# A decoder trunk on eight Trainium2 cores: the gates' projection in fp32, four pieces of the contraction side by side on TensorE

## The chip, the cores and the metric

The kernel runs on all 8 cores of one Trainium2 chip (two dies of four cores). The metric is the device time of the slowest core, in microseconds. Each core computes the 128 output rows of one block of the sequence; the cores do not talk to each other. Core c gets the first c + 1 blocks of the sequence, shifted so that they end at the last of eight blocks and padded with zeros ahead, so that all cores run the same program.

## What is computed

With x of 1024 tokens x 1024 features (fp32), the reference is, cut to what matters:

```python
u = rmsnorm(x, norm_g)
z = u @ w_in                     # 12 wide groups of 512 columns and 16 narrow ones
ff, mi, mf = the 16 narrow columns: forget gates of 8 attention heads,
                                  input and forget gates of 4 mLSTM heads
y_rg  = rglru(...) * silu(rg_gate)
y_fox = forgetting_attention(fq, fk, fv, ff, ...) * silu(f_gate)
y_ml  = mlstm(mq, mk, mv, mi, mf, ...) * silu(m_gate)
h = x + concat(y_rg, y_fox, y_ml) @ w_out
out = h + sigmoid(rmsnorm(h, g2) @ w_ple_gate) * (p @ w_ple)
```

The change concerns the projection onto the 16 narrow gate columns, for all 1024 tokens. The gates enter exponentials after cumulative sums over the sequence, so the kernel carries them at about fp32 precision.

## The kernel before

Features lie on partitions. x^T is loaded as sixteen pieces `xraw[n]` of 128 features x 512 tokens (n = 2k + h for feature block k and token half h). ScalarE scales each by the norm's weight and rounds it to fp32r (`xh`, L957); VectorE makes the remainder `xl` (L1327). A wide product is then three fp32r multiplications: high x high, high x low, low x high (`step`, L487 to L491, for most groups). The rms factor of a token is multiplied in afterwards.

TensorE's order of work is written out by hand. `phase(g, blocks, extra)` (L817) runs the 64 steps of a group of columns (8 units of 8 feature blocks), puts the steps of the "own" groups between them (`OWN_AT`), and calls extra jobs ahead of the step numbers given. Phase 1 is the recurrence's input, with these extra jobs among others: `rstd_rows` ahead of step 3, `gate_rows` ahead of step 16, `rg_gates(0, 0)` and `rg_gates(0, 1)` ahead of steps 18 and 20 (the recurrence's gates, fp32, L623), `gate_columns` ahead of step 22, `gate_sums` ahead of step 36, `rg_gates(1, 0)` and `(1, 1)` ahead of steps 50 and 55.

The narrow gates go through these steps. GpSimd splits the weights into a high part in columns 0 to 15, the remainder in 16 to 31, and zeros up to column 96 of `wg` (L460 to L465). `gate_rows` (L625) multiplies them, stationary, with `xh` and `xl` moving: 2 token halves x 8 feature blocks x 2 = 32 fp32r multiplications into 96 partitions of two banks, pC and pV. ScalarE copies both to `gx` (L1042). `gate_columns` (L636) turns them to tokens on partitions, 8 fp32 multiplications with `gx` stationary and 32 columns of the identity moving. VectorE (`gates_raw`, L1428) adds the high and low columns (L1433, L1434), multiplies by the rms factor and adds the bias. Then come ScalarE's logarithms, VectorE's `gates_logs`, TensorE's `gate_sums` (L643), `gates_weights`, `gate_maxima` and so on. VectorE and ScalarE work in the order in which their functions are called; `gate()` counts each step of the chain in `s_gd`.

Weights are loaded by SyncE's queue through rings of ten (`main_raw`) and four (`own_raw`) slots, each freed by TensorE's counts (L406, L413); ScalarE and VectorE split the former (L949, L1310), GpSimd the latter (L475, L477).

SBUF is laid out by hand with `at(name, shape, type, offset)`. The sixteen pieces of `xraw` (L204) share the 32 KB from `RK` with `zx` (pieces 0 to 5), `xc` (6 to 9), `ra` (10, 11), `ri` (12, 13) and `wad` (14, 15), which are written once `xh` and `xl` are made. Before `gate_rows` is done, `zx[0]`, `xc[0]` and `wad` have been written.

Other divided multiplications exist in the kernel: `scores` (L695) works on 64 array rows each for two heads (L708), and `fox_pair` (L730) on 64 array columns each for two heads (L744).

Of the kernel before, what the change touches and what calls it, by code (L numbers as in the profile page):

```python
# [5 lines left out]
ALU = mybir.AluOpType  # L6
ACT = mybir.ActivationFunctionType
AX_X = mybir.AxisListType.X
F32 = mybir.dt.float32
FR = mybir.dt.float32r  # L10

CORES = 8
P = 128
S = 1024
D = 1024
KD = D // P
HALF = 512
NB = S // P
# [5 lines left out]
KB = 1024  # L24
# [8 lines left out]
NG = 16  # L33
# [65 lines left out]
C_NG, C_PG, C_CW, C_CB, C_BA, C_BX, C_LAM, C_TINY, C_EPS, C_VP = 0, 8, 16, 32, 36, 40, 44, 48, 49, 50  # L99
# [1 line left out]

G_BIAS, G_VALID, G_PAD, G_KEEP = 0, 16, 24, 32
G_Q, G_K = 96, 160
N_GC = 224

RD, RA = 12, 14
MD = 8

GD_RAW, GD_LOGS, GD_WEIGHTS, GD_ROWS, GD_MAXIMA, N_GD = 5, 9, 24, 26, 30, 36

def bc(ap, n):

    return ap.unsqueeze(2).broadcast_to([ap.shape[0], ap.shape[1], n])


def bc1(ap, n):

    return ap.unsqueeze(1).broadcast_to([ap.shape[0], n, ap.shape[1]])
# [51 lines left out]
def hybrid(nc, io):  # L170
    ctx = ExitStack()
    with ctx:
# [4 lines left out]
        def at(name, shape, dt, off):  # L177
            size = 4
            for n in shape[1:]:
                size *= n  # L180
            assert BASE + off + size <= top, (name, off, size)
            return nc.alloc_sbuf_tensor_at(name, shape, dt, offset=BASE + off)

        def sem(name):
            return ctx.enter_context(nc.semaphore(name))
# [3 lines left out]
        xh = at("xh", [P, KD, S], FR, 0)  # L189
        xl = at("xl", [P, KD, S], FR, 32 * KB)  # L190
        o = 64 * KB
# [9 lines left out]


        RK = o
        xraw = [at(f"xraw{n}", [P, HALF], F32, RK + 2 * KB * n) for n in range(2 * KD)]  # L204
        zx = [at(f"zx{c}", [P, S], F32, RK + 4 * KB * c) for c in range(3)]
        xc = [at(f"xc{i}", [P, S], F32, RK + (12 + 4 * i) * KB) for i in range(2)]
        ra = at("ra", [P, S], F32, RK + 20 * KB)
# [19 lines left out]

        RB = RV + 16 * KB

        wg = at("wg", [P, KD, 96], FR, RB)  # L230
        wg_raw = at("wg_raw", [P, KD, NG], F32, RB + 3 * KB)
        gx = at("gx", [96, S], F32, RB + 4224)
        dg = at("dg", [P, NB, P], F32, RB + 8 * KB + 256)
        kn = [at(f"kn{i}", [P, FOX_H * FOX_D], F32, RB + 2112 * i) for i in range(2)]
        sq = at("sq", [P, HALF], F32, RB + 4224)
# [12 lines left out]
        o = RB + 12 * KB + 256  # L248
        cst = at("cst", [P, 4, P], F32, o)
        ident, mask, tri, ones = [cst[:, i, :] for i in range(4)]  # L250
        zeros = cst[0:1, :, :].rearrange("p i c -> p (i c)")[:, 1:P + 1]
        prm = at("prm", [P, N_PRM], F32, o + 2 * KB)
        pre = at("pre", [P, 32], F32, o + 2 * KB + 256)
        stat = at("stat", [P, 5, NB], F32, o + 2 * KB + 384)
        rstd, eps_r, half_r, rk_scale, quarter_r = [stat[:, i, :] for i in range(5)]
# [11 lines left out]
        fin = at("fin", [P, 4], F32, o + 800)  # L267
        o += 832

        pT_raw = at("pT_raw", [P, KP, P], F32, o)  # L270
        kw = [at(f"kw{i}", [P, 2, CH], F32, o + 1 * KB * i) for i in range(2)]
        vt = [at(f"vt{i}", [P, 2, CV], F32, o + 2 * KB + 1056 * i) for i in range(2)]
        o += 2 * KB + 2112

        ml_qT = at("ml_qT", [P, ML_H, CH], F32, o)
        ml_og = at("ml_og", [P, HALF], F32, o + 2 * KB)
        hT_h = at("hT_h", [P, KD, P], FR, o)
# [2 lines left out]
        gz = at("gz", [P, NG, NB], F32, o)  # L280
# [8 lines left out]
        df = at("df", [P, ML_H], F32, o + 1920)  # L289
        o += 2 * KB  # L290

        fox_g = at("fox_g", [P, HALF], F32, o)
        ml_c = at("ml_c", [P, 2, CV], F32, o + 2 * KB)
        own_kT = at("own_kT", [P, 2, CH], F32, o + 2 * KB + 1056)
# [7 lines left out]
        o += 4 * KB + 32  # L302
        ml_e = at("ml_e", [P, ML_H, CH], F32, o)
        gc = at("gc", [P, N_GC], F32, o)
        y_rg = at("y_rg", [P, RG_T, P], F32, o + 2 * KB)
        pT_h = at("pT_h", [P, KP, P], FR, o + 4 * KB)
        pT_l = at("pT_l", [P, KP, P], FR, o + 5 * KB)
# [5 lines left out]
        qT = at("qT", [P, FOX_H // 2, P], F32, o)  # L313
        hT_l = at("hT_l", [P, KD, P], FR, o)
        ml_n = at("ml_n", [P, ML_H, CV], F32, o + 4 * KB)


        pS = ctx.enter_context(nc.psum_tensor("pS", [P, 2 * HALF], F32))
# [2 lines left out]
        pC, pV = pCV[:, 0:HALF], pCV[:, HALF:]  # L321
# [7 lines left out]
        l_prm, l_cst, l_wad, l_gc, l_wg, l_pT, l_xo, l_out, l_row = [sem(n) for n in (  # L329
            "params_loaded", "consts_loaded", "rg_weights_loaded", "gate_consts_loaded", "gate_weights_loaded", "p_loaded",  # L330
            "own_x_loaded", "out_saved", "keys_last_row_moved")]
# [6 lines left out]
        s_oh, s_osp, s_wg = sem("own_weights_hi"), sem("own_weights_split"), sem("gate_weights_split")  # L338
# [14 lines left out]
        s_gx = sem("gate_rows_saved")  # L353
# [48 lines left out]
        def _(sp):  # L402
# [49 lines left out]
            for i, (cs, _) in enumerate(END):  # L452
                sp.wait_ge(s_fin, 2 * i + 2)
                sp.dma_start(io["out"][:, cs], ht[:, cs]).then_inc(l_out, 16)
            sp.wait_ge(l_out, 16 * len(END))

        @block.gpsimd
        def _(g):

            g.memset(wg[:, :, 2 * NG:].bitcast(F32), 0.0).then_inc(s_wg, 1)  # L460
            g.wait_ge(s_wg, 1)
            g.wait_ge(l_wg, 16)
            g.tensor_copy(wg[:, :, 0:NG], wg_raw[:, :, :]).then_inc(s_wg, 1)
            g.wait_ge(s_wg, 2)
            g.tensor_tensor(wg[:, :, NG:2 * NG], wg_raw[:, :, :], wg[:, :, 0:NG], ALU.subtract).then_inc(s_wg, 1)  # L465

            for j in range(len(OWN_STEPS)):
                i = j % OWN_RING
                g.wait_ge(l_own[i], 16 * (j // OWN_RING + 1))
                if j == O_PLE:  # L470

                    g.wait_ge(s_sc, FOX_H - 2)
                if j == O_PLE + KP:
                    g.wait_ge(s_av, 3)
                g.tensor_copy(own_h[i][:, :], own_raw[i][:, :]).then_inc(s_oh, 1)  # L475
                g.wait_ge(s_oh, j + 1)
                g.tensor_tensor(own_l[i][:, :], own_raw[i][:, :], own_h[i][:, :], ALU.subtract).then_inc(s_osp, 1)  # L477
            for n in LOW_POOL:
                g.wait_ge(s_lh, n + 1)
                g.tensor_tensor(late_l[n][:, :], late_raw[n][:, :], late_h[n][:, :], ALU.subtract).then_inc(s_lsp, 1)  # L480

        @block.tensor
        def _(pe):
            mm = nc.tensor.matmul
# [8 lines left out]
            def half(h):  # L493
                return slice(h * HALF, (h + 1) * HALF)
# [3 lines left out]
            for k in range(KD):  # L498
                for h in range(2):
# [7 lines left out]
                    for b in blocks:  # L507
                        mm(V_BANK[b], xl[:, k, b * P:(b + 1) * P], main_h[k][:, :], start=False, stop=False)
                        last = mm(V_BANK[b], xh[:, k, b * P:(b + 1) * P], main_l[k][:, :], start=False, stop=(k == KD - 1))
# [114 lines left out]

            def gate_rows():  # L625

                pe.wait_ge(s_wg, 3)
                pe.wait_ge(s_rr, 2)
                pe.wait_ge(s_vs, 6)
                for h, bank in enumerate((pC, pV)):  # L630
                    for k in range(KD):
                        mm(bank[0:96, :], wg[:, k, :], xh[:, k, half(h)], start=(k == 0), stop=False)
                        last = mm(bank[0:96, :], wg[:, k, :], xl[:, k, half(h)], start=False, stop=(k == KD - 1))
                    last.then_inc(s_g, 1)

            def gate_columns():  # L636

                pe.wait_ge(s_gx, 2)
                for b in range(NB):
                    last = mm(pV[:, 2 * NG * b:2 * NG * (b + 1)], gx[:, b * P:(b + 1) * P], ident[0:96, 0:2 * NG], start=True, stop=True)  # L640
                last.then_inc(s_gt, 1)

            def gate_sums():  # L643
# [234 lines left out]
            for p in range(FOX_H // 2):  # L878
                a, b = 2 * p, 2 * p + 1
# [56 lines left out]
        def _(act):  # L936
            af = nc.scalar.activation

            def half(h):
                return slice(h * HALF, (h + 1) * HALF)  # L940
# [12 lines left out]
            for k in range(KD):  # L953
                for h in range(2):
                    n = 2 * k + h
# [83 lines left out]
            main_hi(*range(KD + 5, KD + 10))  # L1039
            for h, bank in enumerate((pC, pV)):  # L1040
                act.wait_ge(s_g, h + 1)
                af(gx[:, half(h)], bank[0:96, :], ACT.Copy).then_inc(s_gx, 1)  # L1042
            rg_sigmoids(0)
            rg_decays(0)

# [245 lines left out]
        def _(dve):  # L1291
            v = nc.vector
            stt = v.scalar_tensor_tensor

            def half(h):
                return slice(h * HALF, (h + 1) * HALF)
# [4 lines left out]
            for i in range(2):  # L1301
                last = v.memset(vt[i][:, :, CH:], 1.0)
# [20 lines left out]
            for k in range(KD):  # L1323
                for h in range(2):
                    n = 2 * k + h
# [91 lines left out]
            def gate(ins):  # L1417
                gd[0] += 1
                ins.then_inc(s_gd, 1)
                dve.wait_ge(s_gd, gd[0])  # L1420
# [7 lines left out]
            def gates_raw():  # L1428
                dve.wait_ge(s_gt, 1)
                dve.wait_ge(l_gc, 16)  # L1430
                parts = pV[:, 0:2 * NG * NB].rearrange("p (b c) -> p c b", c=2 * NG)
                gate(stt(qk_g[:, :], gc[:, G_Q:G_Q + FOX_D], FOX_D ** -0.5, gc[:, G_K:G_K + FOX_D], ALU.mult, ALU.mult))
                gate(v.tensor_copy(gz[:, :, :], parts[:, NG:, :]))  # L1433
                gate(v.tensor_tensor(gz[:, :, :], parts[:, 0:NG, :], gz[:, :, :], ALU.add))  # L1434
                gate(v.tensor_tensor(gz[:, :, :], gz[:, :, :], bc1(rstd, NG), ALU.mult))
                gate(v.tensor_tensor(gz[:, :, :], gz[:, :, :], bc(gc[:, G_BIAS:G_BIAS + NG], NB), ALU.add))

            def gates_logs():
# [60 lines left out]
            rg_conv(0, 1)  # L1499
            main_lo(*range(KD + 5, KD + 10))  # L1500
            gates_raw()
            rg_gate(0)
            rg_input(2)
# [252 lines left out]
def build_program(bacc):  # L1756
    nc = bacc("TRN2", target_bir_lowering=False, num_devices=CORES)
    shapes = {"xT": [D, S], "x": [NB, P, D], "gc": [P, N_GC], "pT": [PLE, P], "prm": [P, N_PRM], "cst": [P, 4, P],
              "wad": [P, 2, RG_T, P], "w_gates": [P, KD, NG], "w_all": [len(ALL_GROUPS), D, HALF],
# [68 lines left out]
```

## Time and profile before

| | us |
|---|---|
| device time, median of 3 runs | 380.84 (380.39 to 381.79) |
| span of the profiled execution, slowest core (its own device time is not listed beside it) | 379.0 |
| spans of the eight cores | 374.6 to 379.0 |
| TensorE busy | 361.7 (95%) |
| VectorE busy | 209.4 (55%) |
| ScalarE busy | 194.1 (51%) |
| GpSimd busy | 91.0 (24%) |

All rows are of one profiled execution, on its slowest core (core 6). PE is TensorE's multiplications, PEld its loads of stationary operands, DVE VectorE, ACT ScalarE, POOL GpSimd, and SPq the load queue. L with a number is a line of the kernel. Multiplications are pipelined: consecutive ones overlap, and the distance between starts tells what one costs. A timeline row with xN merges N consecutive records of one line; its duration runs to the end of the last. An fp32 multiplication (not fp32r) leaves two records, one for each pass.

### The profile page before, as it was taken

Reading aid. Unit: us, or ns where it says so; the run is one execution under the profiler, and the core shown is the slowest. Engines: PE = TensorE matmul, PEld = TensorE weight load, DVE = VectorE, ACT = ScalarE, POOL = GpSimd, SP = SyncE. Lnnn points to the kernel's source line nnn. Section 1 sums busy time; section 2 is a strip of 40 time slices with the busy share of each in tenths; the row PEclk is TensorE's granted clock in tenths of the full one; section 3 lists DMA queues with packets and bytes.
Section 4 is the critical chain, followed back from the end, with each engine's and each line's share of the span. In section 5 each row is a group of like instructions: output and inputs, shape, how many; then the busy total and the mean of one; then the engine's idle time right before and its main releaser. Section 6 shows DMA issues by size and latency. Waiting matters only on the chain. (4 is left out here: it accounts for less than half of the span.)

```text
span 379.0 us, 4832 instructions; the slowest of 8 cores (374.6 to 379.0 us)
## 1 busy us (share of the span) xinstructions
PE 361.7 (95%) x1765; PEld 283.1 (75%) x1765; DVE 209.4 (55%) x382; ACT 194.1 (51%) x344; POOL 91.0 (24%) x91
## 2 busy tenths in 40 slices
PE   0999999999999999999989999999999999999995
PEld 0888887768875777777767888888888857567884
DVE  2744472625698964882535102423314679777876
ACT  3656662443946835745730102411516578676675
POOL 0100185712000046510000000066385000122520
PEclk9999999999999999999999999999999999999998
DMA  6989964301120221200520000932141896264841
GB/s 179 312 278 299 318 221 110 111 29 53 30 57 0 55 86 56 84 1 2 136 85 2 0 2 30 251 88 83 55 133 49 235 293 194 84 195 140 270 147 56
DMA packets 24391, 45.55 MB, mean 120 GB/s; under 512 B 2864, under 2 KB 3760, under 8 KB 24368
## 3 DMA queue, kind: packets, MB, share of 16 engines
q1 hardware_dynamic: 23664, 44.56, 39.3%
q10 hardware_dynamic: 704, 0.69, 0.6%
q8 instruction: 14, 0.23, 0.3%
q14 instruction: 9, 0.07, 0.1%
HBM read 44.64 MB, written 0.52 MB: 119 GB/s over the span
## 5 line engine op out<-in xcount | busy, mean ns | idle before, releaser
L475 POOL CAST own_h<-own_raw 128x512 fp32r<-128x512 f32 x40 | 28.0, 699 | 247.6 <-DMA own_raw<-in_w_own 192.6
L489 PE MATMUL pA<-main_h,xh 128*128 128x512 f32 x188 | 78.4, 417 | 1.9 <-DVE main_l L1310 1.6
L491 PE MATMUL pA<-main_h,xl 128*128 128x512 f32 x188 | 73.7, 392 | 0.0
L490 PE MATMUL pA<-main_l,xh 128*128 128x512 f32 x188 | 73.3, 390 | 0.0
L1310 DVE TENSOR_TENSOR main_l<-main_raw,main_h 128x512 fp32r<-128x512 f32 x82 | 57.9, 741 | 12.8 <-ACT main_h L949 12.3
L477 POOL TENSOR_TENSOR own_l<-own_raw,own_h 128x512 fp32r<-128x512 f32 x40 | 55.9, 1397 | 3.2
L949 ACT ACTIVATE main_h<-main_raw 128x512 fp32r<-128x512 f32 x82 | 47.4, 624 | 14.0 <-DMA main_raw<-in_w_all 13.6
L489 PEld LDWEIGHTS pA<-main_h,xh 128*128 128x128 f32 x188 | 35.3, 188 | 10.9 <-DVE main_l L1310 4.4
L491 PEld LDWEIGHTS pA<-main_h,xl 128*128 128x128 f32 x188 | 35.3, 188 | 7.8
L490 PEld LDWEIGHTS pA<-main_l,xh 128*128 128x128 f32 x188 | 35.4, 188 | 6.6 <-issue 0.7
L489 PE MATMUL pA<-xh,main_h 128*128 128x512 f32 x64 | 27.4, 428 | 0.0
L1378 DVE SCALAR_TENSOR_TENSOR xc<-zx,prm,xc 128x512 f32<-128x512 f32 (+3 forms) x24 | 24.1, 1008 | 2.5 <-ACT xc L999 1.8
L491 PE MATMUL pA<-xh,main_l 128*128 128x512 f32 x64 | 25.0, 390 | 0.0
L490 PE MATMUL pA<-xl,main_h 128*128 128x512 f32 x64 | 25.0, 390 | 0.0
L1564 DVE TENSOR_SCALAR kw<-pA,col_kw 128x128 f32<-128x128 f32 x28 | 8.5, 344 | 28.3 <-ACT vt L1121 28.3
L1327 DVE SCALAR_TENSOR_TENSOR xl<-xraw,prm,xh 128x512 fp32r<-128x512 f32 x16 | 11.9, 751 | 21.0 <-ACT xh L957 20.7
L1534 DVE TENSOR_REDUCE hs<-sq 128x8 f32<-128x512 f32 x9 | 6.2, 685 | 31.1 <-ACT sq L1083 31.1
L1121 ACT ACTIVATE vt<-pA,stat 128x256 f32<-128x256 f32 x16 | 7.5, 471 | 25.1 <-PE pA L491 25.1
L957 ACT ACTIVATE xh<-xraw,prm 128x512 fp32r<-128x512 f32 x16 | 11.5, 724 | 14.6 <-DMA xraw<-in_xT 9.9
L623 PE MATMUL pS<-xc,wad 128*128 128x512 f32 x32 | 15.1, 595 | 0.9 <-DVE xc L1378 0.9
L489 PEld LDWEIGHTS pA<-xh,main_h 128*128 128x128 f32 x64 | 12.0, 188 | 3.6 <-issue 1.2
L490 PEld LDWEIGHTS pA<-xl,main_h 128*128 128x128 f32 x64 | 12.0, 188 | 3.4 <-issue 1.2
(358 smaller groups left out, 705.0 us busy)
## 6 DMA issues: line engine op xcount, KB each, us to landing
main_raw<-in_w_all SPq DMA_DIRECT2D x40, 256.0 KB, 6.2
own_raw<-in_w_own SPq DMA_DIRECT2D x36, 256.0 KB, 2.7
main_raw<-in_w_out SPq DMA_DIRECT2D x24, 256.0 KB, 4.6
xraw<-in_xT SPq DMA_DIRECT2D x16, 256.0 KB, 8.2
xn<-in_x SPq DMA_DIRECT2D x8, 512.0 KB, 8.7
main_raw<-in_w_own SPq DMA_DIRECT2D x12, 256.0 KB, 5.0
late_raw<-in_w_gate SPq DMA_DIRECT2D x10, 256.0 KB, 6.7
main_raw<-in_w_gate SPq DMA_DIRECT2D x6, 256.0 KB, 8.6
```

The lines of the kernel that those rows point to most:

```text
L475: g.tensor_copy(own_h[i][:, :], own_raw[i][:, :]).then_inc(s_oh, 1)
L477: g.tensor_tensor(own_l[i][:, :], own_raw[i][:, :], own_h[i][:, :], ALU.subtract).then_inc(s_osp, 1)
L489: mm(bank, st_h, mv_h, start=first, stop=False)
L490: mm(bank, st_h, mv_l, start=False, stop=False)
L491: return mm(bank, st_l, mv_h, start=False, stop=last)
L623: mm(pS[:, half(gate)], wad[:, gate, c, :], xc[c % 2][:, half(h)], start=True, stop=True).then_inc(s_rgp, 1)
L949: af(main_h[i][:, :], main_raw[i][:, :], ACT.Copy).then_inc(s_mh, 1)
L957: af(xh[:, k, half(h)], xraw[n][:, :], ACT.Identity, scale=prm[:, C_NG + k:C_NG + k + 1])\
L1310: v.tensor_tensor(main_l[i][:, :], main_raw[i][:, :], main_h[i][:, :], ALU.subtract).then_inc(s_msp, 1)
L1327: stt(xl[:, k, half(h)], xraw[n][:, :], prm[:, C_NG + k:C_NG + k + 1], xh[:, k, half(h)], ALU.mult, ALU.subtract).then_inc(s_xl, 1)
L1378: stt(xc[c % 2][:, lo:hi], zx[c % 3][:, lo - j:hi - j], prm[:, tap:tap + 1], xc[c % 2][:, lo:hi], ALU.mult, ALU.add).then_inc(s_cv, 1)
L1564: last = v.tensor_scalar(to[:, i, :], bank[:, i * CH:(i + 1) * CH], w, None, ALU.mult)
```

## The change

The gate weights are multiplied with the norm's weight by GpSimd and stay fp32, 16 columns and 16 zero columns. `gate_rows` takes the unscaled `xraw` as moving operand, one fp32 multiplication for each feature block and token half; block k goes to the 32 array columns, and PSUM partitions, that begin at 32 (k mod 4). Blocks 4 to 7 accumulate onto blocks 0 to 3. The four partial sums, on 128 partitions, are added by `gate_columns`, whose moving operand is a new matrix of ones and zeros, 16 columns wide, loaded with the gate constants. VectorE's copy and addition fall away. Six pieces of x (0, 1, 6, 7, 14, 15) get places elsewhere, so that what is written before `gate_rows` doesn't cover them.

```diff
-N_GC = 224
+G_SUM = 224
+N_GC = G_SUM + NG
-GD_RAW, GD_LOGS, GD_WEIGHTS, GD_ROWS, GD_MAXIMA, N_GD = 5, 9, 24, 26, 30, 36
+GD_RAW, GD_LOGS, GD_WEIGHTS, GD_ROWS, GD_MAXIMA, N_GD = 3, 7, 22, 24, 28, 34
...
-        wg = at("wg", [P, KD, 96], FR, RB)
+        wg = at("wg", [P, KD, 2 * NG], F32, RB)
-        gx = at("gx", [96, S], F32, RB + 4224)
+        gx = at("gx", [P, S], F32, RB + 4224)
...
+        x_at = {n: RK + 2 * KB * n for n in range(2 * KD)}
+        x_at[0] = o
         pT_raw = at("pT_raw", [P, KP, P], F32, o)
...
+        x_at[1], x_at[6] = o, o + 2 * KB
         ml_qT = at("ml_qT", [P, ML_H, CH], F32, o)
...
+        x_at[7] = o
         fox_g = at("fox_g", [P, HALF], F32, o)
...
+        x_at[14], x_at[15] = o + 2 * KB, o + 4 * KB
         y_rg = at("y_rg", [P, RG_T, P], F32, o + 2 * KB)
...
+        xraw = [at(f"xraw{n}", [P, HALF], F32, x_at[n]) for n in range(2 * KD)]
...
-            g.memset(wg[:, :, 2 * NG:].bitcast(F32), 0.0).then_inc(s_wg, 1)
-            g.wait_ge(s_wg, 1)
+            g.memset(wg[:, :, NG:], 0.0).then_inc(s_wg, 1)
+            g.wait_ge(l_prm, 16)
             g.wait_ge(l_wg, 16)
-            g.tensor_copy(wg[:, :, 0:NG], wg_raw[:, :, :]).then_inc(s_wg, 1)
-            g.wait_ge(s_wg, 2)
-            g.tensor_tensor(wg[:, :, NG:2 * NG], wg_raw[:, :, :], wg[:, :, 0:NG], ALU.subtract).then_inc(s_wg, 1)
+            g.tensor_tensor(wg[:, :, 0:NG], wg_raw[:, :, :], bc(prm[:, C_NG:C_NG + KD], NG), ALU.mult).then_inc(s_wg, 1)
...
-                pe.wait_ge(s_wg, 3)
+                pe.wait_ge(s_wg, 2)
                 pe.wait_ge(s_rr, 2)
                 pe.wait_ge(s_vs, 6)
                 for h, bank in enumerate((pC, pV)):
                     for k in range(KD):
-                        mm(bank[0:96, :], wg[:, k, :], xh[:, k, half(h)], start=(k == 0), stop=False)
-                        last = mm(bank[0:96, :], wg[:, k, :], xl[:, k, half(h)], start=False, stop=(k == KD - 1))
+                        to = slice(2 * NG * (k % 4), 2 * NG * (k % 4 + 1))
+                        last = mm(bank[to, :], wg[:, k, :], xraw[2 * k + h][:, :], start=(k < 4), stop=(k >= 4))
                     last.then_inc(s_g, 1)
...
                 pe.wait_ge(s_gx, 2)
+                pe.wait_ge(l_gc, 16)
                 for b in range(NB):
-                    last = mm(pV[:, 2 * NG * b:2 * NG * (b + 1)], gx[:, b * P:(b + 1) * P], ident[0:96, 0:2 * NG], start=True, stop=True)
+                    last = mm(pV[:, NG * b:NG * (b + 1)], gx[:, b * P:(b + 1) * P], gc[:, G_SUM:G_SUM + NG], start=True, stop=True)
...
-                af(gx[:, half(h)], bank[0:96, :], ACT.Copy).then_inc(s_gx, 1)
+                af(gx[:, half(h)], bank[:, :], ACT.Copy).then_inc(s_gx, 1)
...
-                parts = pV[:, 0:2 * NG * NB].rearrange("p (b c) -> p c b", c=2 * NG)
+                z = pV[:, 0:NG * NB].rearrange("p (b c) -> p c b", c=NG)
-                gate(v.tensor_copy(gz[:, :, :], parts[:, NG:, :]))
-                gate(v.tensor_tensor(gz[:, :, :], parts[:, 0:NG, :], gz[:, :, :], ALU.add))
-                gate(v.tensor_tensor(gz[:, :, :], gz[:, :, :], bc1(rstd, NG), ALU.mult))
+                gate(v.tensor_tensor(gz[:, :, :], z, bc1(rstd, NG), ALU.mult))
...
+    parts = np.where((i[:, None] % (2 * NG)) == np.arange(NG)[None, :], 1.0, 0.0).astype(f32)
+        gc = np.concatenate([gc, parts], axis=1)
```

## Rows read from the trace of the kernel before

**Rows 1.** The page: span, TensorE's busy time, its granted clock in 40 slices.
```profile
span 379.0 us, 4832 instructions; the slowest of 8 cores (374.6 to 379.0 us)
...
PE 361.7 (95%) x1765; PEld 283.1 (75%) x1765; DVE 209.4 (55%) x382; ACT 194.1 (51%) x344; POOL 91.0 (24%) x91
...
PEclk9999999999999999999999999999999999999998
```

**Rows 2.** The waits of TensorE: waiting line, releaser, total us, times, longest.
```profile
PE pA L489 <- DVE main_l L1310: 1.6, 3, 0.9
```

**Rows 3.** The waits of the load queue, same columns.
```profile
SPq L409 <- PE pA L491: 166.1, 61, 46.4
```

**Rows 4.** Timeline of TensorE, gate_rows: start, duration, engine, line, out<-in, shapes.
```profile
70.34 0.39 PE L632 MATMUL pCV<-xh,wg 128*96 128x512 f32 x1
...
77.52 0.39 PE L633 MATMUL pCV<-xl,wg 128*96 128x512 f32 x1
77.75 0.39 PE L489 MATMUL pA<-xh,main_h 128*128 128x512 f32 x1
```

**Rows 5.** Timeline of TensorE, the recurrence's first gates.
```profile
79.79 1.88 PE L623 MATMUL pS<-xc,wad 128*128 128x512 f32 x4
...
81.73 0.40 PE L490 MATMUL pA<-xl,main_h 128*128 128x512 f32 x1
```

**Rows 6.** Timeline of TensorE, the first scores.
```profile
303.88 0.40 PE L491 MATMUL pA<-main_h,xl 128*128 128x512 f32 x1
304.21 0.69 PE L708 MATMUL pS<-keys,qT 64*128 64x512 f32 x1
304.22 0.69 PE L708 MATMUL pCV<-keys,qT 64*128 64x512 f32 x1
304.74 0.59 PE L708 MATMUL pS<-keys,qT 64*128 64x512 f32 x1
...
306.13 0.50 PE L712 MATMUL pS<-sums_r,ones_r 2*128 2x512 f32 x1
```

**Rows 7.** Timeline of TensorE's weight loads, the first scores.
```profile
304.32 0.19 PEld L708 LDWEIGHTS pS<-keys,qT 64*128 64x128 f32 x1
```

**Rows 8.** Timeline of TensorE, an undivided fp32 step and the divided value product.
```profile
154.55 0.71 PE L784 MATMUL pCV<-vt,kw 128*128 128x130 f32 x4
155.02 0.48 PE L489 MATMUL pA<-main_h,xh 128*128 128x512 f32 x1
...
324.03 1.97 PE L744 MATMUL pO<-probsT,vals 128*64 128x128 f32 x32
```

**Rows 9.** Timeline of TensorE, gate_columns.
```profile
86.69 1.87 PE L640 MATMUL pCV<-cst,gx 96*128 96x32 f32 x16
```

**Rows 10.** Timeline of VectorE, the gates' chain.
```profile
88.86 0.29 DVE L1433 COPY gz<-pCV 128x128 f32<-128x128 f32 x1
89.18 0.29 DVE L1434 TENSOR_TENSOR gz<-pCV,gz 128x128 f32<-128x128 f32 x1
...
99.25 0.42 DVE L1453 SCALAR_TENSOR_TENSOR col_c<-pCV,gc 128x32 f32<-128x32 f32 x2 [0.37 <-PE pCV L650]
```

**Rows 11.** Timeline of TensorE, the sums and the wait for the convolution.
```profile
97.80 0.39 PE L491 MATMUL pA<-xh,main_l 128*128 128x512 f32 x1
98.14 0.43 PE L647 MATMUL pCV<-gf,cst 128*128 128x64 f32 x2
...
115.22 1.98 PE L623 MATMUL pS<-xc,wad 128*128 128x512 f32 x4 [0.85 <-DVE xc L1378]
```

**Rows 12.** Timeline of ScalarE behind the step.
```profile
74.59 0.57 ACT L1042 ACTIVATE gx<-pCV 96x512 f32<-96x512 f32 x1
77.95 0.60 ACT L1042 ACTIVATE gx<-pCV 96x512 f32<-96x512 f32 x1 [2.78 <-PE pCV L633]
78.56 1.28 ACT L1010 ACT_TABLE_LOAD   x1
80.85 0.69 ACT L1010 ACTIVATE ra<-pS,prm 128x512 f32<-128x512 f32 x1 [1.00 <-PE pS L623]
```

**Rows 13.** Timeline of GpSimd.
```profile
73.42 1.62 POOL L477 TENSOR_TENSOR own_l<-own_raw,own_h 128x512 fp32r<-128x512 f32 x1
```

More of the change, by code:

```diff
@@ L203, in hybrid @@
         RK = o
-        xraw = [at(f"xraw{n}", [P, HALF], F32, RK + 2 * KB * n) for n in range(2 * KD)]
         zx = [at(f"zx{c}", [P, S], F32, RK + 4 * KB * c) for c in range(3)]
```

## The prediction

> **What bounds the kernel now.** I read the page first, then the waits, then the timeline around the changed step on each engine. The page says that TensorE works in 95% of a span of 379.0 us at a granted clock of 9 tenths or more in the slices around the step [rows 1]; the other compute engines are at 55% or less. What is left is its start and its end. Between these the kernel is one long list of multiplications in a fixed order, and TensorE time that is taken out of the list is gained, unless a wait further down gives it back. The list of waits shows few such: after the start TensorE has no named wait over 0.9 us [rows 2]. The load queue waits for TensorE instead, 166.1 us for ring slots that multiplications free [rows 3], so loads are paced by TensorE and move with it.
>
> The step is the gates' projection: 32 multiplications with 96 stationary and 512 moving columns. The first starts at 70.34, the next unit's first at 77.75, which is 7.41 us or 0.232 us each [rows 4]. That they show 0.39 us each is pipelining: start to start counts.
>
> **The new step on TensorE.** It is 16 multiplications instead of 32, but their operands are fp32 and no longer rounded. What those cost here is shown by the gates of the recurrence: two source multiplications at 79.79 are four records (two passes each), and the second multiplication after them starts at 81.73; less one ordinary 0.23 that is 1.71 us, or 0.43 us for one pass of 512 columns, twice an ordinary one [rows 5]. The new step has 16 x 2 = 32 passes, so 32 x 0.43 = 13.7 us if nothing overlaps. All depends on the four pieces on 32 columns each running at the same time: then a round of four multiplications takes two pass times, and the step 2 halves x 2 rounds x 2 passes = 8 pass times, 8 x 0.43 = 3.44 us.
>
> The trace has no step with four pieces, but two with two. In the scores, two fp32 multiplications on 64 array rows each run as pairs: a record to pS at 304.21 and one to pCV at 304.22, the next such pair at 304.74 [rows 6]. The first pass of the second multiplication starts with the first pass of the first one, it does not queue behind the latter's second pass. In the attention's value product the array is divided by columns as here, in two pieces of 64: 32 passes of 128 columns take 1.97 us with the last one's tail, 0.06 each, against 0.47 / 4 = 0.12 each for four undivided passes of 130 columns, start to the start behind them [rows 8]. That is two at a time. Bounds for four pieces are then four at a time (3.44 us) and none at a time (13.7 us); I take four, as both divisions seen run all the pieces that they have, with starts only 0.01 apart.
>
> Dividing the array costs something at its borders. The scores' 4 pairs take 1.92 us from 304.21 to 306.13 where 4 x 0.43 = 1.72, so 0.20 more, and 304.21 comes 0.33 after the last undivided one instead of 0.23, another 0.10 [rows 6]. I charge all 0.3 us. The page "TensorEngine Tiling (Array Packing)" of the Trainium skill, section "Key Properties", says that a change of the tiling mode drains the engine. By that rule, the trace agrees: 0.3 us for a switch in and out, against 0 without a drain, which would make the total 376.7.
>
> New step: 3.44 + 0.3 = 3.74 us. TensorE saves 7.41 - 3.74 = 3.67 us.
>
> By the measured pack of three column pieces on the Trainium skill's page "TensorE: Matmul & The Clock Gate", section "Measured speedup vs the span model" (2.38 times), four pieces would give some 3.2 times and the step would be an estimated 13.7 / 3.2 + 0.3 = 4.6 us, the total 377.9. No run here shows four pieces yet.
>
> **Column sums.** The transposition back is 16 records in 1.87 us, 0.12 each, with 96 rows and 32 moving columns [rows 9]. It becomes 16 records with 128 rows and 16 moving columns. Passes with 128 rows and 130 moving columns take 0.12 too [rows 8], so neither rows nor moving columns set this time: 0. Bounds: 16 columns less at 0.43 / 512 us each in 16 records is 0.2 less, the same amount more if rows count.
>
> **VectorE.** Two steps leave the gates' chain, a copy of 0.29 and an addition of 0.29 us, with the gaps 2 x 0.32 = 0.64 us [rows 10]. This is on no path that lasts: the chain's next use of TensorE is the sums at 98.14, which sit at a fixed place in the list and started 0.33 after the multiplication before, so waited about 0.1 us for the chain. VectorE then waits for their result and goes on at 99.25, however early it was ready [rows 10, 11]. I book 0.1 us of gain. From 99.25 on VectorE works nearly without pause until the convolution for which TensorE waits 0.85 us at 115.22 [rows 11]; that wait stays, as both ends move together.
>
> **ScalarE.** Its two copies of the projection cover 128 partitions rather than 96, at the same 512 columns, so 0.58 us each as now. The first started at 74.59, when ScalarE was done with five weight roundings; the second had to wait 2.78 us for TensorE [rows 12]. With the first half ready near 72.3 and the second at 74.1, both follow at 74.6 and 75.2. Then comes the table load of 1.28 us, to about 77.1, and the first tanh, whose input is ready at 80.85 - 3.67 = 77.2 [rows 12]. So ScalarE just follows; were it late, 0.1 to 0.3 us would be the price, at the second pair of recurrence gates.
>
> **GpSimd and loads.** GpSimd loses a cast and clears less, long before the step. At 73.42 + 1.62 = 75.0 it has split its tenth own piece [rows 13], and this phase of the list uses only eight, the seventh and eighth behind the step: cover holds with TensorE 3.7 us earlier. Its new wait for the parameters is met before ScalarE's first work on x, and the own weights' splits queue behind it: nothing. The constants' load grows by 16 columns in 224 and is needed only at 83 us. The six pieces of x that lie elsewhere are loaded by the same 16 transfers in the same order; no wait is added for them, and what later overwrites the new places comes after 74 us. All of this: 0.
>
> **Sum.** 3.67 + 0.1 = 3.8 us. The profiled execution has a span of 379.0 us, 1.84 below the median of the runs, 380.84, which is what lies around the span and the difference between executions; I take the difference over to the median: 380.84 - 3.8 = 377.0 us. Errors of 0.8 to either side take in the borders (0 to 0.6), the columns step and ScalarE: 376.2 to 377.9.
>
> **Rivals.** First, only two passes run at a time: the second pass of a piece has to start before the next piece's first, so passes overlap as (A2, B1), (B2, C1) and the 16 multiplications take 17 pass times. The step is 17 x 0.43 + 0.3 = 7.6 us against 7.41, the total 380.9, no change. Against it speaks that the first slot of the scores holds two records already [rows 6]; for it, that nothing here shows more than two at once. The Trainium skill's page "TensorE: Matmul & The Clock Gate", section "The mechanism", calls matmuls strictly first in, first out in start and end. By that rule, if a multiplication's two passes stand together in the stream, this rival would hold; the trace's pairs speak against such a reading, as the scores' starts alternate between the two outputs. Chance 0.12.
>
> Second, weights are loaded without cover: each of the 8 slots is preceded by its loads, at 0.19 us (128 columns) as the upper bound [rows 7], 1.5 us in all; the gain is 2.3 and the total 378.5. In the scores a second load starts at 304.32, under the running first pass [rows 7], which is against it. Chance 0.06.
>
> Third, slower: four pieces of 32 columns do not overlap at all, as from a form of the divided array that the trace has not used. Then the step takes 13.7 + 0.3 = 14.0 us, 6.6 more than now, on TensorE's path: 387.4. It decides from 7.4 us on, that is, when fewer than about two passes run together (13.7 / 1.93). Both divisions in the trace speak against it [rows 6, 8]. Chance 0.07.
>
> Fourth, the gain arises and is eaten further down, as a load or VectorE chain that now hides within 4 us of slack becomes the wait. VectorE's chain is the candidate; but it starts from TensorE's results at 88.6 and 99.25 and moves with it [rows 10, 11]. Half the gain lost would be 378.9. Chance 0.04.
>
> **How the numbers follow.** The forecast has 0.71. A measurement of this kernel tells about 0.5% (1.9 us) from no change. Faster by more than that, below 378.9: forecast, second rival and half the fourth, 0.79. The same: the first rival and the rest, 0.14. Slower: 0.07. The forecast's own range is 376.2 to 377.9; with the second and fourth rival it holds a little under 0.8, so it reaches to the first rival's 380.9.
>
> **What would show it.** Right: four records of the new step starting within about 0.03 us, the next four 0.43 later, the step near 3.7 us; again 32 records, but each some 0.6 long; the first recurrence gates at 76.1; VectorE's wait for the sums grown to about 1 us; TensorE's wait at the convolution still 0.85 us. Wrong: starts in pairs or singly; weight loads before each slot; ScalarE's tanh late against TensorE; or later waits of TensorE that grew by as much as the step shrank.

## The result, and the profile after

The changed kernel takes 377.01 us (median of 6 runs, 376.61 to 378.32) against 380.64 us (380.14 to 381.79, 6 runs of the kernel before on the same chip). The ratio is 0.9906, with a 95% interval of 0.9893 to 0.9920: 0.9% faster. A kernel on all eight cores has a second, slower state in some of its executions; all medians and ratios here and below are of runs in the fast state, without one run each of e2 and e5, three of e7 and two of the kernel before. The profiled execution took 376.78 us at a span of 374.9 us on its slowest core, core 3.

The first two rows are the page of the changed kernel, which answer to [rows 1]. TensorE's share of the span went up although it does less: the span shrank with it.

```profile
span 374.9 us, 4830 instructions; the slowest of 8 cores (370.8 to 374.9 us)
...
PE 358.9 (96%) x1765; PEld 280.2 (75%) x1765; DVE 207.7 (55%) x380; ACT 193.5 (52%) x344; POOL 90.8 (24%) x90
```

The timeline of TensorE around the step answers to [rows 4] and [rows 5]:

```profile
71.58 0.39 PE L496 MATMUL pA<-xh,main_l 128*128 128x512 f32 x1
71.90 3.64 PE L638 MATMUL pCV<-xraw,wg 128*32 128x512 f32 x32
75.47 0.50 PE L494 MATMUL pA<-xh,main_h 128*128 128x512 f32 x1
75.81 0.40 PE L495 MATMUL pA<-xl,main_h 128*128 128x512 f32 x1
...
77.64 1.88 PE L628 MATMUL pS<-xc,wad 128*128 128x512 f32 x4
```

The step lasts from 71.90 to 75.47, 3.57 us instead of 7.41, for 32 records as before. That all four pieces are at work shows in how many records have started: the same timeline, cut to the narrow stretch 71.85 to 71.95, shows four, and the busy time by stretches of 0.43 us (columns: length; TensorE's busy time and, in brackets, the records that touch the stretch; the same for the loads; granted clock, 1.00 being full; DMA share and GB/s) shows four new ones in each, since a record of 0.59 us reaches into the next stretch.

```profile
71.90 0.64 PE L638 MATMUL pCV<-xraw,wg 128*32 128x512 f32 x4
```

```profile
71.90:72.33 0.43, 0.43 (x4) 0.16 (x8) 1.00 0.49 29
72.33:72.76 0.43, 0.43 (x8) 0.13 (x4) 1.00 0.72 48
```

The first row also has eight weight loads, so the second passes' loads are done under the first passes. The second round of four starts 0.45 us behind the first, and the later rounds follow at 0.43 us, so at most 0.02 us are paid for loads there.

ScalarE answers to [rows 12]. Its copies follow each other at once, in one row of two, and the table load behind them ends at 78.41, before the tanh's input is there: it still waits 0.28 us for TensorE.

```profile
76.06 1.06 ACT L1048 ACTIVATE gx<-pCV 128x512 f32<-128x512 f32 x2
77.13 1.28 ACT L1016 ACT_TABLE_LOAD   x1
78.70 0.69 ACT L1016 ACTIVATE ra<-pS,prm 128x512 f32<-128x512 f32 x1 [0.28 <-PE pS L628]
```

VectorE answers to [rows 10]. The copy and the addition are gone, but a later step of the same chain takes 1.47 us; the wait for the sums grew from 0.37 to 0.61 us.

```profile
86.69 0.29 DVE L1439 TENSOR_TENSOR gz<-pCV,stat 128x128 f32<-128x128 f32 x1
87.02 0.56 DVE L1440 TENSOR_TENSOR gz<-gz,gc 128x128 f32<-128x128 f32 x1
87.62 1.47 DVE L1391 TENSOR_SCALAR ra<-ra 128x512 f32<-128x512 f32 x1
...
96.92 0.42 DVE L1457 SCALAR_TENSOR_TENSOR col_c<-pCV,gc 128x32 f32<-128x32 f32 x2 [0.61 <-PE pCV L656]
```

TensorE's waits answer to [rows 2] and [rows 11]; none has taken the gain.

```profile
PE pS L628 <- DVE xc L1384: 0.9, 1, 0.9
...
PE pA L494 <- DVE main_l L1316: 0.8, 2, 0.5
```

To follow the gain through the kernel without the scatter of the start, I take for each core the distance from the start of the last undivided multiplication ahead of the step (71.58 in the rows above) to later landmarks in TensorE's timeline, and the median over the eight cores:

| us after that start | before | after | gain |
|---|---|---|---|
| the step's successor | 7.64 | 3.89 | 3.75 |
| first recurrence gates (L628) | 9.68 | 6.06 | 3.62 |
| sums | 27.92 | 24.33 | 3.59 |
| third pair of recurrence gates, rg_gates(1, 0) | 38.85 | 35.16 | 3.69 |
| first scores | 232.36 | 228.55 | 3.81 |
| last instruction | 307.06 | 303.27 | 3.79 |

The gain arises in the step, and it is all there at the end. Two small additions come later: 0.1 us inside the sums, and 0.12 us between the third pair and the scores, at a multiplication that reads `kw` (L752 before). TensorE waited 0.2 us for VectorE there on three of the eight cores before, and on one after; that this is the 0.12 us is not shown.

### The profile page after: what moved, and what is told of

Same layout as the page of the kernel before. It is cut to its first block and busy times, and to the rows that moved or that the text cites. A ratio compares the mean times of both kernels' runs of the same rounds, so it can differ in the third digit from the quotient of the medians.

```text
span 374.9 us, 4830 instructions; the slowest of 8 cores (370.8 to 374.9 us)
## 1 busy us (share of the span) xinstructions
PE 358.9 (96%) x1765; PEld 280.2 (75%) x1765; DVE 207.7 (55%) x380; ACT 193.5 (52%) x344; POOL 90.8 (24%) x90
## 5 line engine op out<-in xcount | busy, mean ns | idle before, releaser
L480 POOL CAST own_h<-own_raw 128x512 fp32r<-128x512 f32 x40 | 29.2, 731 | 243.7 <-DMA own_raw<-in_w_own 188.8
L628 PE MATMUL pS<-xc,wad 128*128 128x512 f32 x32 | 15.1, 595 | 0.9 <-DVE xc L1384 0.9
```

The source lines that it names most:

```text
L628: mm(pS[:, half(gate)], wad[:, gate, c, :], xc[c % 2][:, half(h)], start=True, stop=True).then_inc(s_rgp, 1)
```

## The experiments

Twelve kernels were run. Their medians in us, the ratio to the kernel before on the same chip with its interval, and two landmarks of the kind above. The runs are from several chips: the kernel before took 380.95 us on that of e1 to e4, 380.88 on that of e5 to e8 and 380.51 on that of e9 to e12. So versions from different chips are compared by ratio or by landmark.

| | median | ratio (95%) | to first rec. gates | to the end |
|---|---|---|---|---|
| before | 380.64 | | 9.68 | 307.06 |
| after | 377.01 | 0.9906 (0.9893 to 0.9920) | 6.06 | 303.27 |
| e1 one group | 386.96 | 1.0160 (1.0132 to 1.0188) | 16.34 | 313.72 |
| e2 two groups | 380.68 | 0.9996 (0.9978 to 1.0013) | 9.48 | 306.87 |
| e3 same group twice | 376.95 | 0.9892 (0.9869 to 0.9914) | 6.13 | 303.43 |
| e4 undivided | 387.11 | 1.0166 (1.0133 to 1.0200) | 16.03 | 313.38 |
| e5 split step | 377.30 | 0.9898 (0.9866 to 0.9930) | 6.43 | 303.69 |
| e6 sums alone | 380.51 | 0.9983 (0.9965 to 1.0002) | 9.68 | 307.05 |
| e7 x moved alone | 380.37 | 0.9989 (0.9968 to 1.0009) | 9.68 | 307.12 |
| e8 transposed | 377.03 | 0.9896 (0.9866 to 0.9925) | 6.06 | 303.41 |
| e9 GpSimd later only | 377.63 | 0.9923 (0.9907 to 0.9939) | 6.06 | 303.32 |
| e10 transposed, GpSimd later | 376.21 | 0.9884 (0.9867 to 0.9901) | 6.06 | 302.70 |
| e11 convolution first | 377.18 | 0.9906 (0.9890 to 0.9922) | 6.06 | 303.61 |
| e12 all three | 376.08 | 0.9879 (0.9864 to 0.9894) | 6.06 | 302.75 |

**How many pieces run at once: e1, e2, e4.** e1 sends all pieces to one group of columns.

```diff
-                        to = slice(2 * NG * (k % 4), 2 * NG * (k % 4 + 1))
-                        last = mm(bank[to, :], wg[:, k, :], xraw[2 * k + h][:, :], start=(k < 4), stop=(k >= 4))
+                        to = slice(0, 2 * NG)
+                        last = mm(bank[to, :], wg[:, k, :], xraw[2 * k + h][:, :], start=(k == 0), stop=(k == KD - 1))
...
+    parts[2 * NG:] = 0.0
```

> As the changed kernel, but all eight pieces go to the same 32 array columns; everything else is kept. Theory (the gain is four groups at work at once): the 32 passes stand one behind the other, 32 x 0.43 = 13.7 us instead of 3.4, the step 14.0 us and the whole 10.3 us longer than the changed kernel, 387.3 us. Rival (the gain comes from halving the number of multiplications, from the two VectorE steps or from the narrower weights, not from working at once): the step stays near 4 us and the whole within 1 us of 377.0.

e2 takes two groups.

```diff
-                        to = slice(2 * NG * (k % 4), 2 * NG * (k % 4 + 1))
-                        last = mm(bank[to, :], wg[:, k, :], xraw[2 * k + h][:, :], start=(k < 4), stop=(k >= 4))
+                        to = slice(2 * NG * (k % 2), 2 * NG * (k % 2 + 1))
+                        last = mm(bank[to, :], wg[:, k, :], xraw[2 * k + h][:, :], start=(k < 2), stop=(k >= KD - 2))
...
+    parts[4 * NG:] = 0.0
```

> As the changed kernel, but with two groups of 32 columns instead of four. Theory: the time goes as passes divided by groups, 16 x 0.43 + 0.3 = 7.2 us, 3.4 more than with four, 380.4 us in all, no better than the kernel before. Rival (two at once is all that the array does, and four gave the same): as with four, 377.0 us.

e4 has one product of 96 columns, as the kernel before, but in fp32.

```diff
-        wg = at("wg", [P, KD, 2 * NG], F32, RB)
+        wg = at("wg", [P, KD, 96], F32, RB)
...
-                        to = slice(2 * NG * (k % 4), 2 * NG * (k % 4 + 1))
-                        last = mm(bank[to, :], wg[:, k, :], xraw[2 * k + h][:, :], start=(k < 4), stop=(k >= 4))
+                        last = mm(bank[0:96, :], wg[:, k, :], xraw[2 * k + h][:, :], start=(k == 0), stop=(k == KD - 1))
...
+    parts[2 * NG:] = 0.0
```

> As the changed kernel, with fp32 operands, but 96 stationary columns (16 of weights, 80 zeros) as one undivided product, as wide as before. Theory: 32 passes x 0.43 = 13.7 us with no border, so 0.2 to 0.3 us less than with one group of 32; the whole 387.0 us. This is what fp32 alone costs, 6.3 us more than the rounded operands of before. Rival (stationary width counts, so that narrow pieces are cheaper by themselves): clearly over one group of 32 columns, by the wider loads of 32 x 0.05 = 1.6 us.

The step in the timeline of TensorE, with the row behind it, for e1, e2 and e4 in this order:

```profile
71.76 13.92 PE L638 MATMUL pCV<-xraw,wg 128*32 128x512 f32 x32
85.61 0.50 PE L494 MATMUL pA<-xh,main_h 128*128 128x512 f32 x1
```

```profile
71.66 7.06 PE L638 MATMUL pCV<-xraw,wg 128*32 128x512 f32 x32
78.65 0.50 PE L494 MATMUL pA<-xh,main_h 128*128 128x512 f32 x1
```

```profile
72.11 13.89 PE L637 MATMUL pCV<-xraw,wg 128*96 128x512 f32 x32
85.44 0.79 PE L494 MATMUL pA<-xh,main_h 128*128 128x512 f32 x1
```

The same 32 passes take 13.85 us in one group (71.76 to 85.61), 6.99 in two and 3.57 in four: the time goes as one over the number of groups. With fp32 and no division the kernel is slower than before by 1.7%. So nearly all of the gain comes from four pieces at once, fp32 being the price at which it is had. Two groups about break even: the ratio is 0.9996, and the end comes 0.19 us earlier than before. Between e1 and e4 the first recurrence gates differ by 0.31 us (16.34 and 16.03), which is the border of a division. (The record behind e4's step starts early and is long, 0.79 us, so its start isn't the end of the step; the landmark is used.) The 32 records last 13.92 us at 32 columns and 13.89 at 96: the stationary width doesn't count, and that rival falls.

**Whether the order matters: e3.**

```diff
-                    for k in range(KD):
+                    for k in (0, 4, 1, 5, 2, 6, 3, 7):
```

> As the changed kernel, with the same four groups and the same multiplications, in the order of pieces 0, 4, 1, 5, 2, 6, 3, 7, so that each multiplication is followed by one on the same columns. Theory A (starts are in program order: a multiplication that waits for its columns holds up those behind it): neighbours on different columns still overlap, but two on the same ones don't; starts at 0, 2, 2, 4, 4, ... pass times, 18 passes in all, 7.7 + 0.3 = 8.0 us, the whole 381.3 us. Theory B (each group takes from a queue of its own, far ahead): 8 passes as before, 377.0 us.

It ran as theory B said. The timeline, cut to 71.25 to 71.33 and to 71.2 to 71.4, shows three and four records under way within 0.04 us, although each multiplication is followed in the program by one on the same columns:

```profile
71.30 0.64 PE L638 MATMUL pCV<-xraw,wg 128*32 128x512 f32 x3
...
71.30 0.66 PE L638 MATMUL pCV<-xraw,wg 128*32 128x512 f32 x4
...
71.30 3.68 PE L638 MATMUL pCV<-xraw,wg 128*32 128x512 f32 x32
```

The starts of a round are 0.013 us apart, where the changed kernel has 0.007, and the step is 0.04 us longer. The rows don't say which columns a record is on. But 32 passes in 3.6 us need all four groups at once from the start, so the four first records are pieces 0, 1, 2 and 3: piece 3 stands seventh in the program and starts 0.04 us after the first, while piece 4, second in the program, has to wait for piece 0's columns. So a multiplication that waits for its columns doesn't hold up those for other columns among the next five. The Trainium skill's page "TensorE: Matmul & The Clock Gate", section "The mechanism", calls matmuls strict first in, first out in start; e3 differs, since piece 4 stands ahead of piece 1 in the program, and its columns are busy with piece 0 for two passes after piece 1 has started. The measurement decides: within one group order holds, across groups it doesn't.

**The borders: e5.** `gate_rows(h)` does one token half.

```diff
-                16: [lambda: gate_rows()],
+                16: [lambda: gate_rows(0)],
+                17: [lambda: gate_rows(1)],
```

> As the changed kernel, but the two token halves of the step are put at two places, ahead of steps 16 and 17, with one undivided step between them. That adds one more switch into the divided array and out of it. Theory: a pair of switches costs 0.3 us, 377.3 us. Rival (the borders cost nothing that counts; the 0.3 us in the scores was a wait for data): 377.0 us, with the step's two parts 4 x 0.43 = 1.72 us each.

```profile
71.22 0.39 PE L496 MATMUL pA<-xh,main_l 128*128 128x512 f32 x1
71.54 1.92 PE L638 MATMUL pCV<-xraw,wg 128*32 128x512 f32 x16
73.40 0.50 PE L494 MATMUL pA<-xh,main_h 128*128 128x512 f32 x1
```

Each part lasts 1.86 us for 4 x 0.43 = 1.72, and starts 0.32 instead of 0.23 us behind its predecessor. The first recurrence gates come 0.37 us later than in the changed kernel (6.43 and 6.06), the end 0.42. That is one pair of switches, estimated at 0.3. The median of the runs is 0.3 us above the changed kernel's, less than the runs alone can tell.

**The other parts by themselves: e6, e7.** e6 is the kernel before with the sums matrix and without VectorE's two steps; e7 the kernel before with only the lines of the change that move the six pieces of x (`x_at`). The edit of e6 on the kernel before, beside the constants' columns as in the change:

```diff
-                    last = mm(pV[:, 2 * NG * b:2 * NG * (b + 1)], gx[:, b * P:(b + 1) * P], ident[0:96, 0:2 * NG], start=True, stop=True)
+                    last = mm(pV[:, NG * b:NG * (b + 1)], gx[:, b * P:(b + 1) * P], gc[0:96, G_SUM:G_SUM + NG], start=True, stop=True)
...
-                gate(v.tensor_copy(gz[:, :, :], parts[:, NG:, :]))
-                gate(v.tensor_tensor(gz[:, :, :], parts[:, 0:NG, :], gz[:, :, :], ALU.add))
...
+    parts = np.where((i[:, None] % NG) == np.arange(NG)[None, :], 1.0, 0.0).astype(f32)
```

> The kernel before, with the sums matrix (16 moving columns instead of 32 of the identity) and without VectorE's copy and addition; the projection itself as before, 32 rounded multiplications. Theory: VectorE's 0.64 us are off the path, 0.1 to 0.2 us of gain, 380.6 us. Rival (the gates' chain on VectorE sets TensorE's wait at the recurrence's second gates): the wait of 0.85 us at that place falls by 0.6, 380.0 us.

> The kernel before with the six pieces of x at their new places and nothing else. Theory: 0, 380.7 us, since transfers, their order and all waits are the same. Rival (the new places change when the start of the kernel gets its data): the first multiplication or the end of the first phase moves by 0.3 us or more.

e6 gains 0.08 us at the third pair of recurrence gates (38.77 against 38.85) and 0.01 at the end, and TensorE's wait at the convolution is 0.8 us; the rival, that VectorE's chain sets it, falls. e7 moves no landmark by more than 0.06. Both intervals hold 1.

**Is there more: e8 to e12.** In e8 the step back to tokens is eight transpositions and a reduction on VectorE.

```diff
-                    last = mm(pV[:, NG * b:NG * (b + 1)], gx[:, b * P:(b + 1) * P], gc[:, G_SUM:G_SUM + NG], start=True, stop=True)
+                    last = tp(pCV[:, b * P:(b + 1) * P], gx[:, b * P:(b + 1) * P], ident)
...
-                z = pV[:, 0:NG * NB].rearrange("p (b c) -> p c b", c=NG)
+                z = pCV[:, :].rearrange("p (b q c) -> p c b q", q=4, c=2 * NG)[:, 0:NG, :, :]
...
+                gate(v.tensor_reduce(gz[:, :, :], z, AX_X, ALU.add))
```

> As the changed kernel, but the step back to tokens on partitions is eight transpositions of 128 x 128 (one pass each) into two banks, instead of eight fp32 multiplications by the sums matrix (two passes each); VectorE adds the four parts with one reduction of 512 results' worth of input, about 0.7 us, ahead of its multiplication. Theory: TensorE saves 8 x 0.11 = 0.9 us; VectorE's chain grows by 0.7 us, of which the 0.6 us that it waits for the sums now cover most; 376.2 us. Rival (VectorE's chain is on the path by then): the gain is eaten by TensorE's wait at the sums, 377.0 us.

No gain at the end, as the rival said. Ahead of the sums the kernel is 0.91 us earlier than the changed one, at their start 0.40 (23.93 against 24.33), and at the start of the last multiplication 0.10. TensorE now waits for VectorE at the sums,

```profile
95.08 0.43 PE L652 MATMUL pCV<-gf,cst 128*128 128x64 f32 x2 [0.38 <-DVE gi L1449]
```

and the chain of VectorE shows why, with two steps far over what they took before (0.29 us where nothing disturbs them):

```profile
85.44 0.69 DVE L1438 TENSOR_REDUCE gz<-pCV 128x128 f32<-128x512 f32 x1
86.16 0.63 DVE L1439 TENSOR_TENSOR gz<-gz,stat 128x128 f32<-128x128 f32 x1
86.82 1.34 DVE L1440 TENSOR_TENSOR gz<-gz,gc 128x128 f32<-128x128 f32 x1
```

e9 and e10 take GpSimd's work out of that stretch, in the changed kernel and in e8.

```diff
+                if j == 11:
+                    g.wait_ge(s_rd, 4)
                 g.tensor_copy(own_h[i][:, :], own_raw[i][:, :]).then_inc(s_oh, 1)
```

> The changed kernel, with one wait added on GpSimd: it rounds its twelfth own piece only when VectorE has done the four steps of the recurrence's first gate. In the changed kernel VectorE's step on ra at 87.6 takes 1.47 us instead of 0.43 while GpSimd works on that piece. Theory (two SBUF users hold each other up): that step falls back to 0.43 us, VectorE waits for the sums 1 us longer, and the whole stays at 377.0 us since VectorE's chain is not on the path there. Rival (the long step is something else, such as the load of a constant or ScalarE's access): it stays at 1.4 us.

> The kernel with transpositions, with the same wait on GpSimd. Theory: VectorE's chain was what ate the transpositions' gain (0.38 us of wait at the sums, the rest later); 1.0 us shorter, it lets all of it through as far as the sums: 0.8 to 0.9 us below the changed kernel there, and 376.2 us in all. Rival (the gain is lost behind the sums): 0.4 more at the sums, and 376.8 us or more in all.

The steps of VectorE in e9, on ra and at the sums:

```profile
87.11 0.43 DVE L1393 TENSOR_SCALAR ra<-ra 128x512 f32<-128x512 f32 x1
...
96.69 0.42 DVE L1459 SCALAR_TENSOR_TENSOR col_c<-pCV,gc 128x32 f32<-128x32 f32 x2 [1.93 <-PE pCV L658]
```

The step is back at 0.43 us, VectorE waits 1.93 instead of 0.61 us for the sums, and the landmarks stay where they were (303.32 and 303.27); the 0.6 us between the medians of the runs is therefore not put down to the edit. In e10 the transpositions' gain comes through as far as the sums (23.40 against 24.33, 0.93 us). At the first scores 0.78 us of it is left (227.77 against 228.55), at the start of the last multiplication as much (297.77 against 298.55), and at the end 0.57. So the last 0.2 us go behind TensorE's work: from the last multiplication's start to the last instruction e10 takes 4.92 us, e8 4.93 and e12 4.89 (medians over the cores), and no kernel without transpositions more than 4.74. Why, stays open. It isn't TensorE's wait for the attention's probabilities, though that is 1.3 us on e10's slowest core against 0.8 in the changed kernel: on five of its cores it is 0.8 or 0.9.

e11 changes VectorE's order; e12 has this, e8's and e10's edits.

```diff
-            gates_maxima()
             rg_conv(1, 1)
+            gates_maxima()
```

> The changed kernel, with VectorE's second half of the recurrence's convolution ahead of gates_maxima, which takes 2.4 us and whose result is asked for 4 us later. Theory: TensorE's wait of 0.85 us there goes (about 1.0 us of distance between starts), 376.0 us. Rival (a wait is only moved: gates_maxima is late for the spread, or the weight roundings behind it): 377.0 us or a little less.

> Transpositions, GpSimd's wait and the convolution first, all on the changed kernel. Theory: the gains add, 0.8 + 1.0 us, 375.2 us. Rival (they share one chain and what one gains the other can't): 376.0 us, as with the convolution first alone.

e11's theory fell. The wait of 0.85 us in [rows 11] is gone, and the next multiplication that asks VectorE for something waits as long, because `rg_input(5)` stands behind `gates_maxima`:

```profile
115.90 0.50 PE L494 MATMUL pA<-xh,main_h 128*128 128x512 f32 x1 [0.83 <-DVE zx L1375]
```

The fourth pair of recurrence gates gains 1.00 us (40.32 against 41.32), the fifth has lost it again (65.94 against 65.80). e12 is therefore e10, as its rival said: 376.08 and 376.21 us. These two are the fastest versions, 1.2% below the kernel before, 0.8 to 1.0 us below the changed one by the ratios and 0.5 to 0.6 by the landmarks.

## Why the prediction was right

Forecast 377.0 us, measured 377.01; 3.8 us of gain were forecast, and the medians differ by 3.63. The mechanism was right, but that the two times agree to 0.01 us is luck: the kernel before came out 0.20 us below the 380.84 that the sum started from, the gain 0.17 below the forecast, and each kernel's runs scatter over about 1.7 us. The landmarks give 3.79 to 3.81 us, made up of 3.59 for the step (forecast 3.67), 0.1 at the sums (forecast 0.1) and 0.12 at L752, which the sum didn't have.

- **Four at a time.** This was the step that decided, taken from two places with two pieces. e1, e2 and the changed kernel give 13.85, 6.99 and 3.57 us for the same passes. The first rival (two at a time) would have given 7.6 us for the step, and e2 equal to the changed kernel; the third (no overlap) is what e1 shows when it is forced, 387.0 for the 387.4 that it was priced at.
- **Pass time and borders.** The step was forecast at 3.74 us from its predecessor's usual slot, and 3.67 of gain. At the first recurrence gates it was 3.62. The border was 0.3 by the scores, 0.31 by e1 against e4, 0.37 by e5.
- **Loads without cover**, the second rival, fell with the eight loads under the first stretch.
- **The estimate by the Trainium skill's measured pack of three pieces**, 4.6 us, was 1 us too long: four groups gave 13.85 / 3.57 = 3.9 times, not 3.2.
- **Column sums.** Forecast 0. From 84.54 to the second multiplication behind it the profile after has 2.03 us, and before from 86.69 to 88.71 it was 2.02.
- **VectorE.** That its two steps are off the path was right (e6). A size was off: its wait for the sums was to grow to about 1 us and grew to 0.61. The chain, from the first step behind TensorE's result to the last ahead of the sums, takes 9.38 us before and 8.92 after (medians over the cores), 0.46 less instead of 0.64, and 7.75 in e9, where GpSimd works later. So GpSimd's work lies in it and takes 1.17 us of it in the changed kernel; that it takes more than before is argued from this. The 0.1 us booked as gain came, but inside the sums: from the first product of the sums to the next is 0.27 us before (98.14 in [rows 11], then the first row here) and 0.17 after (the other two rows). In e6, 0.08 us of it is there at the third pair, 0.04 at the last multiplication and 0.01 at the end.

```profile
98.41 0.39 PE L648 MATMUL pCV<-gi,cst 128*128 128x64 f32 x2
```

```profile
95.91 0.33 PE L653 MATMUL pCV<-gf,cst 128*128 128x64 f32 x2
96.08 0.39 PE L654 MATMUL pCV<-gi,cst 128*128 128x64 f32 x2
```

- **ScalarE.** "Just follows" was right, but by more than thought: 0.28 us of wait left rather than 0.1.
- **GpSimd, loads, x moved: 0.** For x, e7 bears it out. GpSimd's split of the weights and the loads have no run of their own; that they cost nothing is only argued, from a gain that leaves no room for them.
- **The fourth rival**, the gain eaten later, didn't happen here, and did in e8 and e11 and partly in e10.

## What to carry over

A narrow fp32 product of at most 32 output rows, with its contraction split over the four column groups and the partial sums added by the product that turns them back anyway, took 3.57 us of TensorE for 13.85 us of passes; with two groups it would only have met the rounded form. Count a switch of the array's division at 0.3 to 0.4 us for each pair, so do the divided work in one piece. And a gain on the engine that bounds is whole only as long as what it next asks of the others was early anyway: look at their next waits (0.37, 0.85 us) before trusting a gain that is larger.

## What was not expected of the hardware

Program order doesn't decide across column groups (e3): with neighbours on the same columns the first four records still started within 0.04 us.

GpSimd's work on SBUF holds VectorE up (e9), which can pay for nearly all that is left of GpSimd's operation. In the changed kernel GpSimd's two operations are

```profile
86.83 0.61 POOL L480 CAST own_h<-own_raw 128x512 fp32r<-128x512 f32 x1 [4.53 <-DMA own_raw<-in_w_own]
87.52 1.28 POOL L482 TENSOR_TENSOR own_l<-own_raw,own_h 128x512 fp32r<-128x512 f32 x1
```

and VectorE's step on ra, begun at 87.62, ends at 89.09, just after GpSimd's end at 88.80: 1.04 us more than in e9, where GpSimd starts later. The steps on gz that read and write SBUF alone are struck in the same way (L1440 here, 0.56 us instead of 0.29; 0.63 and 1.34 us in e8); the one that reads PSUM (L1439) is not, at 0.29 us. The page "GPSIMD Engine Reference" of the Trainium skill, section "1. Specifications", says that the two engines share their SBUF interfaces, with contention for VectorE's instructions that have two SBUF inputs or run in a two-port performance mode. The trace agrees for the steps on gz with two SBUF inputs; for the step on ra, which has one, it shows the 1.04 us and not the mode. That GpSimd pays too is only suggested: its subtraction in [rows 13] took 1.62 us, begun while VectorE worked on `xc` (L1378), for 1.28 us in the row above. In this kernel it costs nothing until VectorE's chain is on the path, as in e8.
